# Layer 1 of a two-layer block without outputs for its 16 meta tokens

## The chip, the cores and the metric

The kernel runs on one core of a Trainium2 chip. TensorE multiplies, VectorE (DVE) and ScalarE (ACT) read its results from PSUM, GpSimd (POOL) works between tiles in SBUF, and SyncE (SP) issues most DMAs. The metric is device time in microseconds for one execution of the whole program; the figure of a kernel is the median of its runs.

## The reference

Two transformer blocks in float32, batch 1, 512 sequence tokens, width 1024. The first block has two layers and puts 16 learned meta tokens ahead of the sequence; only the sequence tokens leave it:

```python
h = concatenate([zeros(FRONT), meta_tokens, x])          # FRONT is padding
for l in range(2):
    u = rms_norm(h, ln_mix[l])
    (aq, ak, av, bq, bk, bv, cq, ck, cv, dq, dzf, dzb, di, dg, gz) = split_in(u @ w_in[l])
    y_a = windowed_sink_attention(...)      # 128-token band, meta keys, a sink
    y_b = axial_rope_attention(...)         # normalised and rotated q, k; all keys
    y_c = differential_attention(...)       # two softmaxes per head, one taken from the other
    y_d = hgrn2_bidirectional(...)          # gated linear recurrence, both directions
    gate = sigmoid(gz).reshape(B, L, 4, 1024)
    merged = sum(gate[:, :, n] * (y_n @ w_branch[l, n]) for n in range(4))
    h = h + merged @ w_out[l]
    u = rms_norm(h, ln_ffn[l])
    h = h + (silu(u @ w_ffn_gate[l]) * (u @ w_ffn_up[l])) @ w_ffn_down[l]
return rms_norm(h, ln_final)[:, META_END:]               # sequence tokens alone
```

The second block (a gated delta rule in two directions, a Fourier mix, a convolutional FFN, a context of 256 tokens) takes that output.

## The kernel before

The 528 tokens of block 1 (padding is never computed) lie in five tiles, `TOK`: tile 0 holds the 16 meta tokens, tiles 1 to 4 hold 128 sequence tokens each. Every engine has one program, written out in order by hand for setup, layer 0, layer 1 and the second block, and semaphores join them; within a layer each program runs through norm, projections, attention, gates, recurrence, merge, out, FFN norm and FFN.

**Weights** come as one stream of pieces (512 KB, or 128 KB in the merge) that SP loads in order into three slots (`weights_sync`). ScalarE rounds a piece to fp32r (`weights_hi`), GpSimd takes the rest (`weights_lo`), three pieces ahead of TensorE, and each product is three matmuls: hi x hi, hi x lo, lo x hi (`multiply`). Where features come out (`features_tensor`: qkT, recT, gate, branch, up) 128 x 128 weights stand in the array and the tokens stream past in two halves of 264 columns (`HALVES`). Where tokens come out (`tokens_tensor`: tok, recV, out, down) a tile of tokens stands, 16 or 128 columns of it, and 512 or 256 columns of weights stream past; the five tiles have a PSUM bank each. Plain float32 matmuls, in attention and recurrence, appear as two instructions each.

**Attention.** `groups` lists the query tiles: 5 for the windowed attention a, 5 for the rotary one b, 10 for the differential one c (two heads at a time). A group has four score turns, a softmax (largest of 528, exponential with its sum), a normalisation, and two (c) or four (a, b) value turns, in which TensorE transposes probabilities and multiplies. `attention_turns` alternates units of the c stream with units of the other stream: a, between whose first units the five `rope` turns stand, then b. `with_gates` spreads the first 20 gate products, as 40 halves of 24 matmuls, evenly over these turns; ScalarE copies a half out, and SP stores each gate to DRAM (`gate_store_sync`). All engines follow this one order.

**Recurrence.** 14 levels and a last one of the diagonal (`level_groups`) alternate with 8 state steps (`MARCH`) and the other 12 gates. A level multiplies tiles 1 to 4, and tile 0 too where its width is under 16. Then each tile's output is made (`recurrence_tensor`), normalised over all 20 head tiles, gated and transposed.

**Merge, out, FFN.** Per branch and 128 features: a gate is loaded back (`gate_load_sync`), ScalarE takes its sigmoid, TensorE multiplies the branch, VectorE multiplies and adds. `out` and `down` add into h, the residual, which ScalarE's queue stores to DRAM at the start of each layer and after the last one (`store_residual`), and loads again (`out_scalar`, `inputs_scalar`). The second block reads tiles 1 to 4 of it.

A trace shows the products by line 185, the transposes by line 188, for all stages.

Of the kernel before, what the change touches and what calls it, by code (L numbers as in the profile page):

```python
# [16 lines left out]
P = 128  # L17
# [42 lines left out]
HALVES = [(0, HALF), (HALF, L)]  # L60
TWO = [(0, 512), (512, T2)]
# [162 lines left out]
class Kernel:  # L224
# [105 lines left out]
    def halves(self, key):  # L330
        return self.view(key, P, 0, 1024).rearrange("p (s t) -> p s t", s=2)[:, :, 0:HALF]
# [98 lines left out]
def gate_store_sync(k, l, g):  # L430
    sp = k.sp
    sp.wait_ge(*k.emptied(("gate", l, g, 1)))
    sp.dma_start(k.t["scratch_gate"][g], k.mixers[l]["raw_gate"][:, g % 2, :]).then_inc(
        *k.up(f"gate_stored_{g % 2}", l, g, step=16))


def gate_load_sync(k, l, br, b):
# [6 lines left out]
    sp.dma_start(k.mixers[l]["gate"][:, g % GATES_IN, :], k.t["scratch_gate"][g]).then_inc(  # L444
# [10 lines left out]
def gate_tensor(k, l, g, s):  # L455
# [4 lines left out]
    a, b = HALVES[s]  # L460
# [9 lines left out]
def gate_scalar(k, m, g, s):  # L470
    ac, l = k.ac, m["l"]
    key = ("gate", l, g, s)
    a, b = HALVES[s]
# [99 lines left out]
def rms_scalar(k, n):  # L573
# [3 lines left out]
    for t, (i, first, rows) in enumerate(n["tiles"]):  # L577
        ac.wait_ge(*k.now("squared"))
        ac.activation(junk[0:rows, 0:D], n["source"](i), ACT.Square,
                      accum_out=squares[0:rows, i:i + 1]).then_inc(*k.up("squared"))  # L580
# [39 lines left out]
def norm_scalar(k, n):  # L620
# [3 lines left out]
    def normed(t):  # L624
        i, first, rows = n["tiles"][t]
        ac.wait_ge(*k.at("rms_rate", n["tag"]))
        if t >= 2:
            ac.wait_ge(*k.full(("norm", n["tag"], t - 2, 1)))
        ac.activation(n["normed"][0:rows, t % 2, :], n["source"](i), ACT.Copy,
                      scale=n["squares"][0:rows, i:i + 1]).then_inc(*k.up("normed", n["tag"], t))  # L630
# [331 lines left out]
def groups(kind):  # L962
    return [(i, g) for i in range(NT) for g in range(2 if kind == "c" else 1)]
# [19 lines left out]
def kind_units(kind):  # L983

    count = len(groups(kind))
    for n in range(count + 1):
# [5 lines left out]
        if n:  # L992
            unit = unit + [("normalise", kind, n - 1)]
            for j in range(len(heads_out(kind, groups(kind)[n - 1][1]))):
                yield unit + [("values", kind, n - 1, j)]
                unit = []


def attention_turns():


    def differential():
        yield from kind_units("c")
        yield [("sub_norm", "c"), ("turn_branch", "c")]

    def windowed_then_rotary():
        yield from alternate(kind_units("a"), ([("rope", i)] for i in range(NT)))
        yield [("turn_branch", "a")]
        yield from kind_units("b")
# [18 lines left out]
def valued(k, a, n, j):  # L1028

    last = len(heads_out(a["kind"], groups(a["kind"])[n][1])) - 1  # L1030
# [3 lines left out]
def group_before(k, m, a, n, back):  # L1034
# [6 lines left out]
    return other, len(groups("a")) + n - back  # L1041


def last_head(a, n):
    return len(heads_out(a["kind"], groups(a["kind"])[n][1])) - 1
# [5 lines left out]
def scores_tensor(k, m, a, n, u):  # L1051
    pe, kind = k.pe, a["kind"]
    i, g = groups(kind)[n]
# [21 lines left out]
def metas_tensor(k, a, n):  # L1075

    pe, kind = k.pe, a["kind"]
    i, g = groups(kind)[n]
# [18 lines left out]
def scores_vector(k, m, a, n, u):  # L1097
    ve, kind = k.ve, a["kind"]
    i, g = groups(kind)[n]
# [32 lines left out]
def metas_of(k, a, n):  # L1132

    metas = (*a["at"], "metas", n)
    rows = TOK[groups(a["kind"])[n][0]][1]
# [4 lines left out]
def scores_scalar(k, m, a, n, u):  # L1140
# [3 lines left out]
    rows = TOK[groups("b")[n][0]][1]  # L1144
# [12 lines left out]
def group_rows(a, n):  # L1157
    i, g = groups(a["kind"])[n]
# [150 lines left out]
def values_vector(k, m, a, n, j):  # L1309
# [11 lines left out]
    if j == last:  # L1321
# [7 lines left out]
        else:  # L1329
            if a["kind"] == "b" and n == 0:  # L1330
                for t in range(NT):
# [85 lines left out]
def branch_ready(k, m, kind):  # L1417
# [6 lines left out]
    return k.emptied((l, kind, "out", len(groups(kind)) - 1))  # L1424


def branch_tensor(k, m, kind, ring, banks):
# [3 lines left out]
    for t, first, rows in TILES:  # L1431
# [14 lines left out]
def branch_vector(k, m, kind):  # L1446
    for t in range(0, NT, 2):
# [12 lines left out]
def attention_tensor(k, m):  # L1460
# [3 lines left out]
    for name, kind, *where in attention_turns():  # L1464
# [14 lines left out]
def attention_vector(k, m):  # L1479
# [3 lines left out]
    for name, kind, *where in attention_turns():  # L1483
# [11 lines left out]
        elif name == "sub_norm":  # L1495
            square = m["score_c"][:, 0, :, :].rearrange("p u t -> p (u t)")[:, 0:NT * MIX].rearrange("p (n d) -> p n d", d=HD)
            y = m["y_c"][:, :, :].rearrange("p i (h d) -> p (i h) d", d=HD)
            ve.wait_ge(*k.emptied((l, "c", "out", len(groups("c")) - 1)))
# [8 lines left out]
def attention_scalar(k, m):  # L1507
# [3 lines left out]
    for name, kind, *where in attention_turns():  # L1511
# [28 lines left out]
def recurrence_turns():  # L1540
    levels = ([("level", i)] for i in range(len(STEPS) + 1))
    states = ([("state", step)] for step in range(len(MARCH)))
# [203 lines left out]
def level_groups(i):  # L1746
# [11 lines left out]
def level_tensor(k, m, i):  # L1758
# [6 lines left out]
    for x, (chunks, half) in enumerate(level_groups(i)):  # L1765
# [13 lines left out]
def level_done(k, l, i):  # L1779

    return k.full((l, "level", i, len(level_groups(i)) - 1))
# [38 lines left out]
def level_vector(k, m, i):  # L1820
# [10 lines left out]
    for x, (chunks, half) in enumerate(level_groups(i)):  # L1831
# [20 lines left out]
def recurrence_tensor(k, m):  # L1852
# [3 lines left out]
    for name, at, *half in recurrence_turns():  # L1856
# [7 lines left out]
    for n in range(NT):  # L1864
# [17 lines left out]
def recurrence_vector(k, m):  # L1882
# [4 lines left out]
    for name, at, *half in recurrence_turns():  # L1887
# [12 lines left out]
    for n in range(NT):  # L1900
# [21 lines left out]
def recurrence_scalar(k, m):  # L1922
# [4 lines left out]
    for name, at, *half in recurrence_turns():  # L1927
# [6 lines left out]
    ac.wait_ge(*k.full((l, "outer", len(MARCH) - 1)))  # L1934
    for d in range(2):
        ac.activation(rec["tail"][d][:, :, :], rec["decay"][d][:, :, :], ACT.Exp).then_inc(*k.up("tail_decay", l, d))
    for n in range(0, NT, 2):
# [12 lines left out]
def merge_tensor(k, m):  # L1950
# [12 lines left out]
def in_halves(x):  # L1963
    return x.rearrange("p (s t) -> p s t", s=2)


def merge_scalar(k, m):
    ac, l = k.ac, m["l"]
    for mark in k.ends(("recurrence", l)):
        ac.wait_ge(*mark)  # L1970
    for br in range(4):
        if br:
            ac.wait_ge(*k.full(("piece", k.index[("branch", l, br - 1, KD - 1), 0])))
        ac.activation(m["branch"][0][:, :, :], m["yT"][:, 2 * br:2 * br + 2, :], ACT.Copy).then_inc(*k.up("branch_hi", l, br))
        for b in range(KD):
            g = br * KD + b
            tile = m["gate"][:, g % GATES_IN, :]
# [3 lines left out]
    for b in range(KD):  # L1981
# [3 lines left out]
        ac.activation(k.uT[0][:, b, :], m["merged"][:, b, :], ACT.Copy).then_inc(*k.up("merged_hi", l, b))  # L1985


def merge_vector(k, m):
    ve, l = k.ve, m["l"]
    for mark in k.ends(("recurrence", l)):  # L1990
        ve.wait_ge(*mark)
    for br in range(4):
        for b in range(KD):
# [6 lines left out]
            ve.tensor_tensor(in_halves(out), in_halves(m["gate"][:, g % GATES_IN, :]), k.halves(("piece", branch)),  # L2000
                             ALU.mult).then_inc(*k.read(("piece", branch)))
            if br:
                ve.wait_ge(*k.emptied(("piece", branch)))
                ve.tensor_tensor(m["merged"][:, b, :], m["merged"][:, b, :], out, ALU.add).then_inc(*k.up("merged", l, br, b))


def merge_pool(k, m):
    po, l = k.po, m["l"]
    for mark in k.ends(("recurrence", l)):
        po.wait_ge(*mark)  # L2010
    for br in range(4):
# [3 lines left out]
        po.tensor_tensor(m["branch"][1][:, :, :], m["yT"][:, 2 * br:2 * br + 2, :], m["branch"][0][:, :, :].bitcast(F32),  # L2015
# [3 lines left out]
    for b in range(KD):  # L2019
        po.wait_ge(*k.at("merged_hi", l, b))  # L2020
        po.tensor_tensor(k.uT[1][:, b, :], m["merged"][:, b, :], k.uT[0][:, b, :].bitcast(F32),
# [1901 lines left out]
```

## Time and profile before

| | |
|---|---|
| median of 3 runs | 4933.22 us (4921.31 to 4942.25) |
| profiled execution | 4926.24 us, span 4924.7 us, mean granted TensorE clock 0.863 |
| TensorE busy | 4092.6 us, 83% of the span, 22548 matmuls |
| its weight loads | 3313.0 us, 67% |
| VectorE, ScalarE, GpSimd | 1434.2, 1387.9, 1289.4 us (29, 28, 26%) |
| DMA | 321.23 MB, mean 65 GB/s |
| chain that ended last | PE 4%, DVE 3%, POOL 1%, ACT 1% of the span |

Busy is the time in which an engine has at least one instruction of its own under way; a matmul overlaps the next, so that its duration is longer than the distance to the next one's start. The granted clock is a share of 2.4 GHz, 0.5 being 1.2 GHz. Layer 0 of block 1 ends near 1525 us, layer 1 near 3016 us, the rest is the second block. In the form `128*16 128x512` the standing operand has 128 rows and 16 columns, and 512 columns stream past it.

### The profile page before, as it was taken

How to read it: one execution, taken by the hardware profiler on the slowest of the kernel's cores; microseconds unless marked ns; L12 is line 12 of the kernel's file. 1: busy time of each engine (PE TensorE's matmuls, PEld its weight loads, DVE VectorE, ACT ScalarE, POOL GpSimd, SP SyncE). 2: the span in 40 equal slices, each digit the busy share in tenths (PEclk: the TensorE clock that was granted, in tenths of full speed). 3: DMA queues.
4: the chain of work that ended last, by engine and by line, in shares of the span. 5: the costliest groups of instructions: out<-in, count | busy, mean ns of one | idle time of the engine just before them, and what ended most of it. 6: DMA issues, size and time to landing. Idle time of an engine off the chain costs nothing. (4 is left out here: it accounts for less than half of the span.)

```text
span 4924.7 us, 54244 instructions
## 1 busy us (share of the span) xinstructions
PE 4092.6 (83%) x22548; PEld 3313.0 (67%) x22548; DVE 1434.2 (29%) x2514; ACT 1387.9 (28%) x2351; POOL 1289.4 (26%) x1172
## 2 busy tenths in 40 slices
PE   5699879769997689879779998558989979796998
PEld 4477668759976467668759974136777665575776
DVE  1333235420000343235420000233334332123641
ACT  2223232332212223332333210222343331223222
POOL 3111021244533111021245531002212310333553
PEclk9777788889998778789889999768988979998999
DMA  5011011232323011111232324400100001231332
GB/s 173 21 37 40 26 59 53 86 110 82 91 77 99 21 39 40 33 59 52 80 116 74 91 77 146 143 30 20 32 18 18 20 18 48 73 98 52 90 91 77
DMA packets 141905, 321.23 MB, mean 65 GB/s; under 512 B 47897, under 2 KB 59545, under 8 KB 141401
## 3 DMA queue, kind: packets, MB, share of 16 engines
q1 hardware_dynamic: 122160, 279.24, 18.8%
q10 hardware_dynamic: 19500, 38.52, 2.3%
q8 instruction: 179, 2.93, 0.2%
q14 instruction: 66, 0.54, 0.0%
HBM read 288.10 MB, written 33.92 MB: 65 GB/s over the span
## 5 line engine op out<-in xcount | busy, mean ns | idle before, releaser
L194 POOL TENSOR_TENSOR weights_lo<-weights,weights_hi 128x1024 fp32r<-128x1024 f32 (+1 forms) x422 | 906.0, 2148 | 2395.6 <-ACT weights_hi L191 2395.6
L185 PE MATMUL psum<-uT_hi,weights_hi 128*128 128x264 f32 x2816 | 881.9, 313 | 48.1 <-issue 20.1
L185 PE MATMUL psum<-uT_hi,weights_lo 128*128 128x264 f32 x2816 | 861.4, 306 | 0.0
L185 PE MATMUL psum<-uT_lo,weights_hi 128*128 128x264 f32 x2816 | 856.8, 304 | 0.0
L191 ACT ACTIVATE weights_hi<-weights 128x1024 fp32r<-128x1024 f32 (+1 forms) x422 | 404.9, 960 | 1115.9 <-PE psum L185 812.3
L185 PEld LDWEIGHTS psum<-uT_hi,weights_hi 128*128 128x128 f32 x2816 | 594.9, 211 | 90.8 <-issue 60.6
L185 PEld LDWEIGHTS psum<-uT_hi,weights_lo 128*128 128x128 f32 x2816 | 595.7, 212 | 0.0
L185 PEld LDWEIGHTS psum<-uT_lo,weights_hi 128*128 128x128 f32 x2816 | 593.0, 211 | 0.0
L185 PE MATMUL psum<-hT,weights 128*128 128x512 f32 (+1 forms) x736 | 268.6, 524 | 7.0 <-DVE hT L194 5.9
L185 PE MATMUL psum<-weights_hi,middle_hi 128*16 128x512 f32 (+1 forms) x616 | 244.9, 398 | 11.3 <-POOL middle_lo L194 11.3
L185 PE MATMUL psum<-weights_hi,middle_lo 128*16 128x512 f32 (+1 forms) x616 | 244.6, 397 | 0.0
L185 PE MATMUL psum<-weights_lo,middle_hi 128*16 128x512 f32 (+1 forms) x616 | 244.1, 396 | 0.0
L185 PEld LDWEIGHTS psum<-hT,weights 128*128 128x128 f32 x736 | 141.3, 195 | 125.4 <-issue 117.9
L185 PE MATMUL psum<-weights_hi,uT_hi 128*128 128x512 f32 (+3 forms) x400 | 151.7, 379 | 66.8 <-POOL uT_lo L194 35.5
L191 ACT ACT_TABLE_LOAD x120 | 154.0, 1283 | 105.0 <-PE psum L185 60.8
L194 DVE TENSOR_TENSOR middle_work<-middle_work,psum 128x528 f32<-128x528 f32 x44 | 31.0, 704 | 494.2 <-PE psum L185 494.2
L185 PE MATMUL psum<-qkT 32*128 32x512 f32 (+6 forms) x480 | 151.9, 449 | 6.4 <-ACT tok L191 2.0
L185 PE MATMUL psum<-u2T_hi,weights_hi 128*128 128x512 f32 x352 | 140.6, 400 | 14.9 <-POOL weights_lo L194 7.7
L194 DVE TENSOR_TENSOR h<-h,psum 128x512 f32<-128x512 f32 (+1 forms) x40 | 27.4, 686 | 427.7 <-PE psum L185 427.7
L185 PE MATMUL psum<-weights_hi,uT_lo 128*128 128x512 f32 (+3 forms) x400 | 151.9, 380 | 0.0
L185 PE MATMUL psum<-weights_lo,uT_hi 128*128 128x512 f32 (+3 forms) x400 | 150.7, 377 | 0.0
L185 PEld LDWEIGHTS psum<-weights_hi,middle_hi 128*16 128x16 f32 (+1 forms) x616 | 108.4, 176 | 48.1 <-POOL middle_lo L194 12.2
(420 smaller groups left out, 6977.7 us busy)
## 6 DMA issues: line engine op xcount, KB each, us to landing
weights<-in_stream SPq DMA_DIRECT2D x443, 512.0 KB, 3.7
scratch_gate<-yT SPq DMA_DIRECT2D x64, 264.0 KB, 2.1
gate<-scratch_gate SPq DMA_DIRECT2D x64, 264.0 KB, 3.5
scratch_h<-h ACTq DMA_DIRECT2D x16, 512.0 KB, 5.0
weights<-in_stream SPq DMA_DIRECT2D x64, 128.0 KB, 3.0
h<-scratch_h ACTq DMA_DIRECT2D x12, 512.0 KB, 5.4
scratch<-scratch_row ACTq DMA_DIRECT2D x8, 528.0 KB, 11.5
bias_c<-scratch ACTq DMA_DIRECT2D x8, 464.0 KB, 5.0
```

The costliest lines, as they stand in the source:

```text
L185: return self.engine.matmul(*a, **k) if self.engine else SILENT
L191: return self.engine.activation(*a, **k) if self.engine else SILENT
L194: return self.engine.tensor_tensor(*a, **k) if self.engine else SILENT
```

## The change

Layer 1 keeps its projections for all 528 tokens, so that the meta tokens remain as keys, values and states. From the queries on it computes for tokens 16 to 527 alone: `first_token(1)` is 16, `tiles_of(1)` leaves out tile 0, and `halves_of_layer(1)` gives two halves of 256 columns in place of 264. Four attention groups go (two of c, one each of a and b), the last state step, tile 0 in the levels and in the recurrence's outputs, and tile 0 of out, of the FFN norm, of down, and of the stores and loads of h. Gates, merge and up go over 512 columns. Layer 0 and the second block are as they were. Every function that listed tiles takes the layer as an argument now; of the edits that repeat a pattern one or two stand here.

```diff
+def first_token(l):
+    return META if l == DEPTH - 1 else 0
+def tiles_of(l):
+    return TILES[1:] if first_token(l) else TILES
+def halves_of_layer(l):
+    a = first_token(l)
+    middle = (a + L) // 2
+    return [(a, middle), (middle, L)]
...
-    sp.dma_start(k.t["scratch_gate"][g], k.mixers[l]["raw_gate"][:, g % 2, :]).then_inc(
+    sp.dma_start(k.t["scratch_gate"][g][:, first_token(l):L], k.mixers[l]["raw_gate"][:, g % 2, first_token(l):L]).then_inc(
...
-    sp.dma_start(k.mixers[l]["gate"][:, g % GATES_IN, :], k.t["scratch_gate"][g]).then_inc(
+    sp.dma_start(k.mixers[l]["gate"][:, g % GATES_IN, first_token(l):L], k.t["scratch_gate"][g][:, first_token(l):L]).then_inc(
...
-    a, b = HALVES[s]
+    a, b = halves_of_layer(l)[s]
...
-def groups(kind):
-    return [(i, g) for i in range(NT) for g in range(2 if kind == "c" else 1)]
+def groups(kind, l):
+    return [(i, g) for i, _, _ in tiles_of(l) for g in range(2 if kind == "c" else 1)]
...
-    for t, first, rows in TILES:
+    for t, first, rows in tiles_of(l):
...
+def steps_of(l):
+    return len(MARCH) - (1 if first_token(l) else 0)
...
-    states = ([("state", step)] for step in range(len(MARCH)))
+    states = ([("state", step)] for step in range(steps_of(l)))
...
-        return [(chunks, half) for chunks in SELF_CHUNKS for half in range(2)]
+        return [(chunks, half) for chunks in SELF_CHUNKS[1 if first_token(l) else 0:] for half in range(2)]
...
-    return [(chunks, half) for chunks in LEVEL_CHUNKS for half in range(2) if not (chunks == (0,) and w >= META)]
+    return [(chunks, half) for chunks in LEVEL_CHUNKS for half in range(2) if not (chunks == (0,) and (w >= META or first_token(l)))]
...
-    for n in range(NT):
+    for n, _, _ in tiles_of(l):
...
-                features_tensor(k, i, lambda kt, x, y: columns_of(m["branch"], kt, x, y), HALVES)
+                features_tensor(k, i, lambda kt, x, y: columns_of(m["branch"], kt, x, y), halves_of_layer(l))
...
-        tokens_tensor(k, ("out", l, nb), lambda kt, first, rows: columns_of(k.uT, kt, first, first + rows), TILES)
+        tokens_tensor(k, ("out", l, nb), lambda kt, first, rows: columns_of(k.uT, kt, first, first + rows), tiles_of(l))
...
-    f["norm"] = norm_spec(k, sp, f"ffn{l}", TILES, lambda i: k.h[0:TOK[i][1], i, :], k.uT, k.c["gain_ffn"][:, l, :], None)
+    f["norm"] = norm_spec(k, sp, f"ffn{l}", tiles_of(l), lambda i: k.h[0:TOK[i][1], i, :], k.uT, k.c["gain_ffn"][:, l, :], None)
...
-            features_tensor(k, x, lambda kt, a, b: columns_of(k.uT, kt, a, b), HALVES)
+            features_tensor(k, x, lambda kt, a, b: columns_of(k.uT, kt, a, b), halves_of_layer(l))
...
-        tokens_tensor(k, ("down", l, nb), lambda kt, first, rows: columns_of(f["middle"], kt, first, first + rows), TILES)
+        tokens_tensor(k, ("down", l, nb), lambda kt, first, rows: columns_of(f["middle"], kt, first, first + rows), tiles_of(l))
...
-def store_residual(k, stage):
-    for i, (first, rows) in enumerate(TOK):
+def store_residual(k, stage, l):
+    for i, first, rows in tiles_of(l):
```

## Rows read from the trace of the kernel before

**Rows 1.** Windows: stretch, us, busy of PE, PEld, DVE, ACT, POOL, clock, DMA, GB/s

```profile
1640.40:1717.30 76.90, 39.95 (x193) 26.58 (x194) 34.81 (x91) 23.34 (x44) 3.85 (x2) 0.65 0.03 11
1717.30:2024.10 306.80, 274.53 (x1431) 215.59 (x1429) 122.89 (x217) 89.10 (x221) 33.08 (x14) 0.77 0.12 37
2024.10:2135.20 111.10, 87.90 (x496) 74.14 (x496) 17.23 (x28) 30.57 (x67) 9.51 (x5) 0.78 0.14 43
2235.50:2384.50 149.00, 144.22 (x1153) 138.01 (x1154) 88.14 (x227) 37.65 (x63) 22.79 (x11) 0.89 0.17 55
2572.60:2598.40 25.80, 7.68 (x41) 6.55 (x41) 6.63 (x12) 20.47 (x30) 12.99 (x11) 0.60 0.08 21
2598.40:2860.70 262.30, 259.38 (x2113) 259.17 (x2114) 15.50 (x22) 70.81 (x89) 131.18 (x66) 0.99 0.30 87
2860.70:3015.20 154.50, 154.50 (x660) 112.46 (x660) 6.17 (x9) 20.17 (x19) 47.95 (x20) 0.99 0.23 68
```

**Rows 2.** TensorE's waits in layer 1's attention: us in total, times, longest

```profile
PE psum L188 <- DVE tok L194: 34.9, 5, 8.2
PE psum L188 <- ACT score_ab L191: 16.9, 4, 6.0
```

**Rows 3.** Timeline, down product of layer 1: start, us, what

```profile
3008.12 0.40 PE L185 MATMUL psum<-weights_hi,middle_hi 128*16 128x512 f32 x1
...
3009.50 0.40 PE L185 MATMUL psum<-weights_hi,middle_hi 128*128 128x512 f32 x1
```

**Rows 4.** Chain that ended last: down product of the second block

```profile
4777.10 126.12 PE psum L185 x528
```

**Rows 5.** Timeline, TensorE: up product of layer 1, then its token projections

```profile
2605.89 0.29 PE L185 MATMUL psum<-uT_hi,weights_hi 128*128 128x264 f32 x1
...
2611.74 0.29 PE L185 MATMUL psum<-uT_hi,weights_hi 128*128 128x264 f32 x1
...
1625.44 0.28 PE L185 MATMUL psum<-weights_hi,uT_hi 128*128 128x256 f32 x1
...
1631.10 0.28 PE L185 MATMUL psum<-weights_hi,uT_hi 128*16 128x256 f32 x1
```

**Rows 6.** Groups by form in the attention: busy us, mean ns, idle before

```profile
L185 PE MATMUL psum<-qkT 32*128 32x512 f32 x64 | 39.2, 693 | 0.0
...
L185 PE MATMUL psum<-qkT 32*16 32x512 f32 x16 | 10.8, 761 | 2.0 <-ACT tok L191 2.0
...
L191 ACT ACTIVATE score_c<-score_c,stat_c 16x528 f32<-16x528 f32 x8 | 5.8, 724 | 8.1 <-DVE stat_c L197 8.1
...
L188 PE MATMUL psum<-ident,y_c 16*128 16x16 f32 x2 | 0.4, 272 | 6.9 <-DVE y_c L200 6.9
```

**Rows 7.** Windows, instructions on uT_hi alone: as rows 1 without the DVE column

```profile
1717.30:2024.10 306.80, 116.90 (x448) 96.45 (x448) 0.00 (x0) 0.00 (x0) 0.77 0.12 37
2024.10:2135.20 111.10, 29.64 (x128) 24.46 (x128) 0.00 (x0) 0.00 (x0) 0.78 0.14 43
```

**Rows 8.** Windows, TensorE alone: a level with and one without the small chunk

```profile
2323.75:2327.40 3.65, 3.65 (x41) 1.00 0.44 132
2334.94:2338.26 3.32, 3.32 (x34) 1.00 0.39 114
```

**Rows 9.** Timeline, TensorE: recurrence outputs of tile 0 and of tile 1

```profile
2396.74 1.03 PE L185 MATMUL psum<-states,tail 128*16 128x128 f32 x4 [9.21 <-DVE tail L194]
...
2399.73 1.22 PE L185 MATMUL psum<-states,tail 128*128 128x128 f32 x4
```

**Rows 10.** Timeline, ScalarE: squares of the FFN norm

```profile
2573.57 1.04 ACT L191 ACTIVATE normed_ffn<-h 16x1024 f32<-16x1024 f32 x1
...
2574.73 1.06 ACT L191 ACTIVATE normed_ffn<-h 128x1024 f32<-128x1024 f32 x1
```

**Rows 11.** Timeline, ScalarE's queue: stores of h at layer 1's two ends

```profile
1528.16 4.42 ACTq L221 DMA_DIRECT2D scratch_h<-h  x5
...
3016.03 3.37 ACTq L221 DMA_DIRECT2D scratch_h<-h  x5
```

More of the change, by code:

```diff
@@ L1040, in group_before @@
     other = m["kinds"]["a"]
-    return other, len(groups("a")) + n - back
+    return other, len(groups("a", a["l"])) + n - back
 def last_head(a, n):
-    return len(heads_out(a["kind"], groups(a["kind"])[n][1])) - 1
+    return len(heads_out(a["kind"], groups(a["kind"], a["l"])[n][1])) - 1
 SCORE_BANKS, OUT_BANKS = range(4), {"c": 4, "a": 5, "b": 5}
@@ L1143, in scores_scalar @@
         return
-    rows = TOK[groups("b")[n][0]][1]
+    rows = TOK[groups("b", a["l"])[n][0]][1]
     key = (*a["at"], "score", n, u)
@@ L1157, in group_rows @@
 def group_rows(a, n):
[L1158 removed]
+    i, g = groups(a["kind"], a["l"])[n]
     rows = TOK[i][1]
@@ L1330, in values_vector @@
             if a["kind"] == "b" and n == 0:
-                for t in range(NT):
+                for t, _, _ in tiles_of(a["l"]):
                     ve.wait_ge(*k.full((a["l"], "branch", "a", t)))
@@ L1423, in branch_ready @@
         return k.at("gated", l)
-    return k.emptied((l, kind, "out", len(groups(kind)) - 1))
+    return k.emptied((l, kind, "out", len(groups(kind, l)) - 1))
 def branch_tensor(k, m, kind, ring, banks):
@@ L1446, in branch_vector @@
 def branch_vector(k, m, kind):
-    for t in range(0, NT, 2):
+    for t in [t for t, _, _ in tiles_of(m["l"]) if t % 2 == 0]:
         key = (m["l"], "branch", kind, t)
@@ L1463, in attention_tensor @@
         pe.wait_ge(*mark)
-    for name, kind, *where in attention_turns():
+    for name, kind, *where in attention_turns(l):
         a = m["kinds"].get(kind)
@@ L1482, in attention_vector @@
         ve.wait_ge(*mark)
-    for name, kind, *where in attention_turns():
+    for name, kind, *where in attention_turns(l):
         a = m["kinds"].get(kind)
@@ L1510, in attention_scalar @@
         k.ac.wait_ge(*mark)
-    for name, kind, *where in attention_turns():
+    for name, kind, *where in attention_turns(l):
         a = m["kinds"].get(kind)
@@ L1779, in level_done @@
 def level_done(k, l, i):
-    return k.full((l, "level", i, len(level_groups(i)) - 1))
+    return k.full((l, "level", i, len(level_groups(i, l)) - 1))
 def factors_vector(k, m, i):
@@ L1830, in level_vector @@
         factors_vector(k, m, i + 1)
-    for x, (chunks, half) in enumerate(level_groups(i)):
+    for x, (chunks, half) in enumerate(level_groups(i, l)):
         key = (l, "level", i, x)
@@ L1855, in recurrence_tensor @@
         pe.wait_ge(*mark)
-    for name, at, *half in recurrence_turns():
+    for name, at, *half in recurrence_turns(l):
         if name == "level":
@@ L1886, in recurrence_vector @@
     factors_vector(k, m, 0)
-    for name, at, *half in recurrence_turns():
+    for name, at, *half in recurrence_turns(l):
         if name == "level":
@@ L1899, in recurrence_vector @@
     y = m["y"][:, :, :].rearrange("p i (h d) -> p (i h) d", d=HD)
-    for n in range(NT):
+    for n, _, _ in tiles_of(l):
         ve.wait_ge(*k.emptied((l, "recurred", n)))
@@ L1926, in recurrence_scalar @@
     factors_scalar(k, m, 0)
-    for name, at, *half in recurrence_turns():
+    for name, at, *half in recurrence_turns(l):
         if name == "state":
@@ L1999, in merge_vector @@
             ve.wait_ge(*k.now("merged"))
-            ve.tensor_tensor(in_halves(out), in_halves(m["gate"][:, g % GATES_IN, :]), k.halves(("piece", branch)),
+            ve.tensor_tensor(in_halves(out, l), in_halves(m["gate"][:, g % GATES_IN, :], l), k.halves(("piece", branch), l),
                              ALU.mult).then_inc(*k.read(("piece", branch)))
@@ L2048, in out_vector @@
     for nb in range(2):
-        for t, first, rows in TILES:
+        for t, first, rows in tiles_of(l):
             key = ("out", l, nb, "tile", t)
@@ L2061, in residual_marks @@
 def residual_marks(k, name, l):
-    return [k.emptied((name, l, nb, "tile", t)) for nb in range(2) for t, _, _ in TILES]
+    return [k.emptied((name, l, nb, "tile", t)) for nb in range(2) for t, _, _ in tiles_of(l)]
 def ffn_layout(k, sp, l):
@@ L2126, in ffn_vector @@
             ve.wait_ge(*k.full(("piece", pieces[x])))
-            ve.tensor_tensor(in_halves(work), in_halves(work), k.halves(("piece", pieces[x])), ALU.mult).then_inc(
+            ve.tensor_tensor(in_halves(work, l), in_halves(work, l), k.halves(("piece", pieces[x]), l), ALU.mult).then_inc(
                 *k.read(("piece", pieces[x])))
     for nb in range(2):
-        for t, first, rows in TILES:
+        for t, first, rows in tiles_of(l):
             key = ("down", l, nb, "tile", t)
@@ L2152, in ffn_pool @@
     k.leave(("ffn", l), "pool")
-def store_residual(k, stage):
-    for i, (first, rows) in enumerate(TOK):
+def store_residual(k, stage, l):
+    for i, first, rows in tiles_of(l):
         k.ac.dma_start(k.t["scratch_h"][first:first + rows, :], k.h[0:rows, i, :]).then_inc(*k.up("h_stored", step=16))
@@ L2298, in inputs_scalar @@
         ac.wait_ge(*mark)
-    for i, (first, rows) in enumerate(TOK):
+    for i, first, rows in tiles_of(DEPTH - 1):
         ac.dma_start(h[0:rows, i, :], t["scratch_h"][first:first + rows, :]).then_inc(*k.up("h_loaded", step=16))
```

77 lines of the change are left out of this document (41 added, 36 removed).

## Prediction

> **What bounds the kernel now.** I read the page first (busy shares, the 40 slices), then cut layer 1 of block 1 into stretches with the windows view, then asked for the waits of TensorE in its attention, the rows by form, and single matmuls on the timeline. The page says that TensorE is busy 83% of the span and no other engine above 29%. The chain that ended last covers only the last tenth of the span, in the second block, and says nothing of layer 1. So layer 1 has to be judged stretch by stretch.
>
> [rows 1] are seven of them. The up and down products (262.3 and 154.5 us) have TensorE busy 99 and 100% of the time at a granted clock of 0.99, that is 2.4 GHz almost throughout: every matmul taken out there shortens the kernel. The recurrence (149.0 us) is busy 97% at 0.89. The attention is another thing: its opening (76.9 us) is half idle, and the two stretches behind it are busy 89 and 79% at a clock of 0.77 and 0.78, so about half of that time is at 1.2 GHz. The norm before the FFN is 70% idle. [rows 2] say what TensorE waits for in the attention: 34.9 us for five results of VectorE in `tok`, which are the five rope turns of the opening, and 16.9 us for four exponentials of ScalarE. After the opening TensorE is the one that is late most of the time.
>
> **The change part by part.** The sum is made against the profiled execution's own 4926.24 us (span 4924.7 us and 1.5 us around it). The median of the three runs shown is 4933.22, 7 us above it.
>
> *Down.* A matmul streams the 512 columns of the weights whether 16 or 128 tokens sit in the array. In [rows 3] six matmuls for the 16 meta tokens start at 3008.12 and the next tile at 3009.50: 1.38 us, 0.230 us each. The change drops 2 halves x 22 slices x 3 products = 132 of the 660: 132 x 0.230 = 30.4 us. The second block has the same product over four tiles with weights of the same size: 528 matmuls in 126.12 us [rows 4], against 154.5 us here, 28.4 us less. I take 30. That row also answers what would be late next: the 22 weight pieces, now 5.6 us apart, reach TensorE in time there, with the same copies on ScalarE and GpSimd.
>
> *Out.* 2 x 8 x 3 = 48 matmuls of the same form: 11.0 us.
>
> *Up.* All 44 pieces x 48 matmuls stay, with 256 instead of 264 columns. In [rows 5] 48 matmuls over 264 columns take from 2605.89 to 2611.74, 0.1219 us each; 48 over 256 columns, in the projections, take 5.66 us, 0.1179 each, though there the weights move and the tokens stand. 2112 x 0.0040 = 8.4 us. The bound below is nothing, if the standing operand sets the pace in this order of operands.
>
> Here a rule speaks against me. In the up stretch weight loads are busy 259.17 of 262.3 us, in the down stretch only 112.46 of 154.5 [rows 1]. The Trainium skill ("Perfetto Trace Analysis", section Identifying the Most-Contended Engine) says to judge TensorE by the busy share of its weight loads and not of its matmuls, and "TensorE: Matmul & The Clock Gate", section LDWEIGHTS, has a load cost by its columns alone. By that the up stretch is bound by loads that the change leaves alone, and its term would be 0 instead of 8.4 us. By the rows it is not so: the 256-column matmuls with 128-column loads came 0.004 us closer together.
>
> *Merge.* 4 x 8 x 2 x 2 x 3 = 384 matmuls with 8 columns fewer: 1.5 us. Its gate rows shrink by 3% on both DMA and ScalarE; SP stores and loads as many of them, in the same places.
>
> *Attention.* Four groups of twenty go: two of differential, one of windowed, one of rotary attention. A meta group costs VectorE and ScalarE as much as a full one (the exponentials over 16 rows take 724 ns) and TensorE nearly as much in the scores (761 against 693 ns) [rows 6]. The lower bound is what TensorE spends on the forms with 16 rows of queries: sixteen groups in that view, from 10.8 to 0.4 us, sum 36 us. The upper bound is that all units cost alike. The order is alternating units of two streams: 61 units of c beside 87 of a, rope and b; after the change 49 beside 71. The five ropes still hold the first ten pairs, so the opening stays. Of the 51 pairs behind it, 39 are left, and of the 26 units of b alone, 22. The 306.8 us of the pairs hold 116.9 us of gate matmuls, the 111.1 us of the end 29.6 [rows 7], and these stay. (306.8 - 116.9) / 51 x 12 = 44.7 and (111.1 - 29.6) / 26 x 4 = 12.5 make 57 us; 3% fewer columns in the gates, 146.5 / 36 x 40 = 163 us with the opening's four halves, add 5: 62 us. I take 50: the 36 of work, the 5, and some 10 of the idle time, since TensorE idles 32.3 + 23.2 us behind the opening [rows 1], in the chains of twenty groups. The 40 half gates come once in 3.8 turns instead of 4.7, so one more may fall into the opening, where the rope hides it.
>
> *Recurrence.* The small chunk goes from eight levels. A level with it takes 3.65 us, one without it 3.32 [rows 8]: 8 x 0.33 = 2.6. The last state step, six small matmuls at the stretch's mean of 149.0 / 1153 = 0.13 us, is 0.8, and 24 half gates x 24 x 0.004 are 2.3. Together 6, at least 0 if VectorE (59% busy) sets the pace. Behind it the output of the first tile goes: from 2396.74 to 2399.73 [rows 9], at the head of a chain that nothing covers, 3 us.
>
> *Norm and copies.* ScalarE squares one tile fewer, 1.16 us [rows 10], and normalises one fewer ahead of the first transposes; of this I count 2 together, 1 to 4. ScalarE issues four stores of h instead of five, twice: 4.42 / 5 and 3.37 / 5 us [rows 11]; with a load in the second block 1.5 us, at least 0, as only the wait for the last landing may count.
>
> Edits that only carry the layer number along cost nothing: they make no instruction. No wait is added and no step moved; layer 0 and the second block are as before.
>
> Sum: 30 + 11 + 8.4 + 1.5 + 50 + 6 + 3 + 2 + 1.5 = 113.4 us; 4926.2 - 113.4 = 4812.8. Halfway between the profiled run and the median the start is 4930, so I say **4816 us**, 2.3% less.
>
> **The rivals.**
> (a) Loads set the pace where tokens or features move over standing weights: nothing for up, merge and all gates. 113.4 - 8.4 - 1.5 - 5 - 2.3 leaves 96: 4833 us. For it: the 259.17 us. Against it: [rows 5].
> (b) The attention gives only part of the 36 us, because its groups are tied by chains over four engines and the gates fill what is freed. With 20 us there, 4846 us. For it: the clock is lowest, 0.65, in the stretch that waits most [rows 1], so filling waits is worth something there. Against it: the chains removed are whole ones.
> (c) The down product comes to wait for weights, whose pieces are due every 5.6 us instead of 7.0: its 30 us are lost, 4846 us. Against it [rows 4].
> (d) Slower than before: the attention's clock. With fewer scores between waits the clock may sit at 1.2 GHz there. TensorE is busy 402 us in the three stretches at 0.76 on average [rows 1]; all at 0.5 it would need 611, 209 us more, and the kernel ends near 5025 us. It decides against the change when that average falls below 0.59 (402 x (0.76 / 0.593 - 1) = 113). Against it: the gates, long dense runs, become a larger share of the turns.
> (e) More than I count: units cost alike and the denser gates lift the clock: 62 us or more there, 4800 us or less.
> (f) The change does not do what it says, a later wait takes back nearly everything: nothing in layer 1 has slack of 113 us, and the second block starts on ScalarE's store of h, which comes earlier by what layer 1 saves.
>
> **How the numbers follow.** Mine 0.70; (a) 0.08, (b) 0.08, (c) 0.02, (d) 0.03, (e) 0.07, (f) 0.02. The bounds of the terms: least 36 + 0 + 2.5 + 0 + 10.5 + 1 + 0 + 28.4 + 0 = 78, that is 4848 us; most 62 + 7 + 3 + 1.5 + 11 + 4 + 8.4 + 30.4 + 2 = 129, that is 4797. Runs of the kernel before lie from 5 us below to 16 us above the profiled one. So the range is 4790 to 4856 us, which takes in (a), (b), (c) and most of (e). A measurement can tell about 0.5%, 25 us. All but (d) and (f) are faster by more: faster 0.95, within 0.5% 0.02, slower 0.03.
>
> **What would show it.** Down: 528 matmuls in 122 to 126 us. Up: 48 matmuls in 5.66 us a piece (5.85 speaks for (a)). Attention, from the first scores to the first product of the recurrence: 445 us instead of 495, an opening still near 77 us, a clock near 0.77. Out: 96 matmuls a half, 22.3 us when warm. Recurrence 143 us. The second block unchanged within a few us. I am wrong if the attention's three stretches shrink by under 30 us, or if their clock drops below 0.7.

## The result, and the profile after

Four runs of the changed kernel have a median of 4787.16 us (4782.38 to 4803.96) against 4927.27 us for four of the kernel before: a ratio of 0.972, 95% interval 0.9683 to 0.9757. The change makes the kernel faster by 140 us where 113 were forecast, and the median lies 2.8 us below the low end of the range, 4790 us. The parts that were taken out gave roughly what was forecast for them; the attention gave more, through the clock of the work that stays, which its term left out.

The execution that left the profile is the longest of the four: 4803.96 us, span 4802.5, which is 122.2 us less than the span before. Its windows, in the stretches and columns of [rows 1]:

```profile
1638.51:1722.97 84.46, 51.12 (x218) 37.39 (x218) 39.00 (x91) 25.91 (x47) 6.21 (x3) 0.64 0.06 19
1722.97:1988.48 265.51, 238.22 (x1244) 192.59 (x1242) 93.83 (x166) 74.10 (x175) 30.56 (x13) 0.78 0.12 39
1988.48:2080.67 92.19, 76.07 (x445) 67.82 (x445) 15.37 (x23) 28.51 (x62) 9.53 (x5) 0.78 0.15 51
2180.30:2321.20 140.90, 136.60 (x1074) 131.68 (x1075) 86.97 (x204) 36.91 (x63) 22.81 (x11) 0.90 0.18 57
2489.84:2513.50 23.66, 7.62 (x33) 6.42 (x33) 6.24 (x10) 17.84 (x25) 12.35 (x9) 0.61 0.11 39
2513.50:2770.14 256.64, 253.79 (x2112) 253.58 (x2112) 15.15 (x22) 70.09 (x89) 130.65 (x66) 0.99 0.29 89
2770.14:2894.30 124.16, 124.16 (x528) 100.11 (x528) 4.82 (x7) 20.13 (x19) 47.99 (x20) 0.99 0.28 85
```

A stretch runs from a stage's first matmul to the next stage's; the recurrence is cut 3 us before the end of its last gate and out right behind its last matmul, in both kernels. Against [rows 1] the three of the attention go from 494.8 to 442.2 us, although the opening holds one half gate more and grows by 7.6. The other stretches, cut in the same way, complete the account:

| stretch | before | after | gain | forecast |
|---|---|---|---|---|
| attention | 494.8 | 442.2 | 52.6 | 50 |
| recurrence | 149.0 | 140.9 | 8.1 | 6 |
| its outputs, to the merge | 41.5 | 37.6 | 3.9 | 3 |
| merge | 87.9 | 84.2 | 3.7 | 1.5 |
| out | 58.7 | 46.8 | 11.9 | 11 |
| FFN norm | 25.8 | 23.7 | 2.1 | 2 |
| up | 262.3 | 256.6 | 5.7 | 8.4 |
| down | 154.5 | 124.2 | 30.3 | 30 |
| all else | 3650.2 | 3646.3 | 3.9 | 1.5 |

TensorE's waits in the attention answer to [rows 2]: the ropes' wait is still there, that of the transposes for exponentials (line 205 now) is down from 16.9 to 2.0 us in this execution. A wait of 5.6 us is another one: a product (line 202) that starts when ScalarE has copied earlier scores out of PSUM.

```profile
PE psum L205 <- DVE tok L211: 31.2, 5, 8.3
...
PE psum L202 <- ACT score_ab L208: 5.6, 1, 5.6
...
PE psum L205 <- ACT score_ab L208: 2.0, 2, 1.2
```

ScalarE's timeline shows why that copy came late: ahead of it stood the rounding of a gate's weights, which waited 4.38 us for its DMA.

```profile
2006.92 1.06 ACT L208 ACTIVATE weights_hi<-weights 128x1024 fp32r<-128x1024 f32 x1 [4.38 <-DMA weights<-in_stream]
2007.88 2.04 ACT L208 ACTIVATE score_ab<-psum 128x512 f32<-128x512 f32 x4
```

In the up product, two starts 48 matmuls apart on the timeline (start, us, what) give 5.71 us a piece, 0.1189 a matmul, where [rows 5] had 5.85 and 0.1219:

```profile
2521.74 0.28 PE L202 MATMUL psum<-uT_hi,weights_hi 128*128 128x256 f32 x1
...
2527.45 0.28 PE L202 MATMUL psum<-uT_hi,weights_hi 128*128 128x256 f32 x1
```

This account adds up to the forecast within 9 us, so it does not by itself say why the median is 140 us down. Two things could: that this one execution is a long one, or that something else is missing. The experiments take that up first.

### The profile page after: what moved, and what is told of

It reads as the page before. It is cut to its first block and busy times, and to the rows that moved or that the text cites. A ratio compares the mean times of both kernels' runs of the same rounds, so it can differ in the third digit from the quotient of the medians.

```text
span 4802.5 us, 53063 instructions
## 1 busy us (share of the span) xinstructions
PE 3996.3 (83%) x22050; PEld 3264.4 (68%) x22050; DVE 1402.6 (29%) x2428; ACT 1366.9 (28%) x2297; POOL 1287.6 (27%) x1170
## 5 line engine op out<-in xcount | busy, mean ns | idle before, releaser
L202 PE MATMUL psum<-uT_hi,weights_hi 128*128 128x264 f32 (+1 forms) x2816 | 874.7, 311 | 47.2 <-issue 20.0
L202 PE MATMUL psum<-uT_hi,weights_lo 128*128 128x264 f32 (+1 forms) x2816 | 856.2, 304 | 0.0
L202 PE MATMUL psum<-uT_lo,weights_hi 128*128 128x264 f32 (+1 forms) x2816 | 850.8, 302 | 0.0
L202 PE MATMUL psum<-weights_hi,middle_hi 128*128 128x512 f32 (+1 forms) x572 | 227.2, 397 | 11.2 <-POOL middle_lo L211 11.2
L202 PE MATMUL psum<-weights_hi,middle_lo 128*128 128x512 f32 (+1 forms) x572 | 226.7, 396 | 0.0
L202 PE MATMUL psum<-weights_lo,middle_hi 128*128 128x512 f32 (+1 forms) x572 | 226.3, 396 | 0.0
L202 PEld LDWEIGHTS psum<-hT,weights 128*128 128x128 f32 x736 | 140.9, 194 | 125.0 <-issue 117.4
L208 ACT ACT_TABLE_LOAD x120 | 154.0, 1283 | 107.6 <-PE psum L202 61.3
L211 DVE TENSOR_TENSOR middle_work<-middle_work,psum 128x528 f32<-128x528 f32 (+1 forms) x44 | 30.6, 696 | 489.3 <-PE psum L202 489.3
L202 PE MATMUL psum<-qkT 32*128 32x512 f32 (+8 forms) x432 | 140.4, 459 | 6.2 <-issue 2.0
L214 POOL TENSOR_SCALAR delta_r_k<-head_ktok,column 128x128 f32<-128x128 f32 x96 | 56.0, 605 | 318.3 <-PE psum L202 318.3
L202 PE MATMUL psum<-u2T_lo,weights_hi 128*128 128x512 f32 x352 | 139.1, 395 | 0.0
```

What stands on the lines that cost most here:

```text
L202: return self.engine.matmul(*a, **k) if self.engine else SILENT
L208: return self.engine.activation(*a, **k) if self.engine else SILENT
L211: return self.engine.tensor_tensor(*a, **k) if self.engine else SILENT
L214: return self.engine.tensor_scalar(*a, **k) if self.engine else SILENT
```

## The experiments

A reading used throughout: the busy time of TensorE times its granted clock is the attention's work in microseconds at 2.4 GHz; the rest of the stretch is idle. Windows rows below are the whole attention of layer 1 unless said otherwise; columns as in [rows 1].

**Both kernels again, unaltered.**

> The changed kernel again, unaltered. Its first profile had 4803.96 us, 122.3 us under the profiled kernel before, while the medians lie 140 us apart. Theory one: the first profile was a long execution of this kernel, and the executions differ only in stretches whose clock moves between its two levels (attention, projections' ends, second block); then the median here is 4784 to 4797 us, ratio 0.972 to 0.976, a second profile differs from the first in those stretches, and up (256.6 us) and down (124.2 us) repeat within 1 us. Theory two: the change saves some 18 us somewhere that the first profile does not show; then every new profile is near 4785 and layer 1 is shorter in it by that much, in the same stretch each time.

> The kernel before against itself: ratio 1.000 within 0.003. Its second profile tells how far the stretches of one kernel differ between executions: theory one has up 262.3 and down 154.5 us again within 1 us, and the attention, the recurrence and the second block off by some us each way, 10 to 20 us together.

The changed kernel: 4789.16 us, 0.9711 (0.9687 to 0.9735). The kernel before: 4921.31 us, 0.9986 (0.9971 to 1.0001). Theory one holds. Up took 256.6 and 256.3 us in the two profiles of the changed kernel, and from the start of down to the second block's first matmul it was 132.7 us in both; what differs is the attention, and the second block (1889.0 instead of 1899.6 us). The kernel before:

```profile
1633.23:2128.21 494.98, 403.00 (x2118) 316.94 (x2118) 174.69 (x336) 142.94 (x332) 46.48 (x21) 0.75 0.10 34
```

and the changed one:

```profile
1643.43:2077.64 434.21, 355.31 (x1903) 289.10 (x1904) 148.13 (x280) 128.21 (x284) 46.32 (x21) 0.78 0.12 39
```

The two profiles of the kernel before agree on 495 us at 0.75. In the changed kernel the clock moved.

**The attention alone, and all but the attention.** In one, only `groups` reads the short list of tiles; in the other it alone keeps the full one (the edit shown):

```diff
 def groups(kind, l):
-    return [(i, g) for i, _, _ in tiles_of(l) for g in range(2 if kind == "c" else 1)]
+    return [(i, g) for i, _, _ in TILES for g in range(2 if kind == "c" else 1)]
```

> The kernel before, with the four attention groups of the meta tokens in layer 1 left out and nothing else (the meta tokens' rows of the attention outputs stay at the zeros that they are set to, so their outputs are not the reference's; the output of the sequence tokens does not read them). Prediction's step: 50 us less, of which 5 are the narrower gates that this run does not have, so 45 us, ratio 0.991. Rival (b): groups tied by chains, 20 us or less, ratio 0.996 or more. Rival (e): units cost alike, 57 us, 0.988. The first profile of the change has its three attention stretches at 442.2 instead of 494.8 us, which would leave some 48 for this run.

> The changed kernel with the four attention groups of the meta tokens put back (computed, and not used). If the parts add up: the change's own time plus the run above's gain, so 4787 + 46 = 4833 us, 0.982 of the kernel before (down 30, out 12, recurrence and its end 12, up 6, merge 4, gates 4 to 5, norm 2, stores 1). If a part of the gain exists only together with the attention's (denser turns at a higher clock), the two parts sum to less than the change: this run would be at 4850 us or more.

The attention alone: 4858.09 us, 0.9854 (0.9831 to 0.9876), by this ratio 72 us less. All but it: 4858.55 us, 0.9851 (0.9828 to 0.9875), 73 us less. The two add up to the whole change, 145 against 142 us in the run beside them. The 4833 us expected for the second run was missed, and 4850 or more was named as the sign that the parts do not add up; but both went by 46 us for the attention. With its 72 the parts give 4787 + 72 = 4859. The second is near the prediction's terms for it (68 us with the gates' 5). The first is not: 72 us without the narrow gates, where 45 were forecast and 57 was the bound above.

```profile
1648.11:2071.63 423.52, 347.00 (x1910) 283.34 (x1910) 148.08 (x283) 128.59 (x284) 46.33 (x21) 0.80 0.12 40
```

```profile
1641.60:2133.38 491.78, 395.79 (x2111) 307.50 (x2112) 173.70 (x333) 142.66 (x332) 46.47 (x21) 0.75 0.10 34
```

With the groups the clock is 0.75 for the third time, without them 0.80.

**Is the clock chance, or narrow gates, or neither?** Two more runs of the change, one with gate products, copies and stores over all 528 tokens (`HALVES` in `gate_tensor` and `gate_scalar`), one unaltered:

> The changed kernel with its gate products, their copies and stores over all 528 tokens again (two halves of 264 columns), all else as in the change. The attention alone gave 71 us in the profile, with wide gates, and the whole change 53 and 61 us in its two. Theory one: that is chance of the clock, and 64 half gates of 24 matmuls, 8 columns more each, cost 0.003 us a matmul: 5 us more in all, 4790 to 4795 us, attention 437 to 445 us. Theory two: narrower gates cost the attention clock; then the attention is near 423 us here at 0.80 and the kernel at 4775 us or less.

> The changed kernel unaltered, a third profile. Its layer 1 attention took 442.2 us at 0.75 and 434.2 us at 0.78 in the two profiles, against 494.9 and 495.0 in the two of the kernel before, and two kernels with wide gates had 421 and 424 us at 0.80. If the clock of the attention is chance within 0.75 to 0.80 in any of these, this one lies anywhere from 420 to 445 us; if narrow gates cost clock, it is 430 us or more again.

Wide gates: 4785.43 us, 0.9727 (0.9689 to 0.9765); unaltered: 4785.59 us, 0.972 (0.9699 to 0.9741).

```profile
1630.63:2051.40 420.77, 343.64 (x1903) 280.37 (x1904) 146.92 (x280) 128.18 (x284) 46.29 (x21) 0.80 0.12 40
```

```profile
1639.41:2063.95 424.54, 349.76 (x1903) 284.49 (x1904) 147.61 (x280) 128.55 (x284) 46.34 (x21) 0.79 0.12 40
```

The third profile has 0.79 with narrow gates, so their width is not what sets it, and the 5 us that they save are too little to be seen in these times. In the recurrence their width may show: from its first matmul to the first of its outputs layer 1 took 158.1 us with wide gates, at a clock of 0.87, and 150.8 to 151.7 us in the three profiles of the change, at 0.89 to 0.91 (layer 0's recurrence, the same in all these kernels, took 155.2 to 159.8). Without the four groups the attention lies between 421 and 442 us in five profiles, at 0.75 to 0.80; with them it had 0.75 each time. Some of it is chance, some is not.

**What lifts it: the spacing of the gates.** The number of gates that stand in the attention is one constant; the others go to the recurrence.

```diff
-GATES, GATES_EARLY = 4 * KD, 20
+GATES, GATES_EARLY = 4 * KD, 24
```

> The changed kernel with 24 of the 32 gates in the attention of both layers instead of 20 (8 instead of 12 in the recurrence): one half gate in 3.2 turns instead of 3.8 in layer 1, in 3.9 instead of 4.7 in layer 0. Theory one, the gain of the attention above the removed work is the clock, which denser gates lift: layer 0's attention, until now 0.73 to 0.75, comes to about 0.78, layer 1's from 0.75 and 0.78 to 0.80 or more; the attention then takes the 8 half gates (23 us at full clock) in nearly its old time (layer 1 some 434, layer 0 some 500 us), each recurrence is some 20 us shorter, and the kernel is near 4750 us. Theory two, the clock differs by chance between executions and density has no part: 0.74 and 0.76 again, the attention is 20 to 25 us longer in each layer, and the kernel stays at 4780 to 4795 us.

> The changed kernel with 16 gates in the attention of both layers and 16 in the recurrence: one half gate in 4.8 turns in layer 1, which is the spacing of the kernel before, and in 5.9 in layer 0. Theory one (density lifts the clock): layer 1's attention falls back to about 0.75, layer 0's to about 0.71; layer 1's attention near 420, layer 0's near 485 us, recurrences 23 us longer, the kernel at 4805 to 4820 us. Theory two (chance): 0.76 and 0.74, attention near 408 and 472 us, the kernel near 4787 us.

With 24: 4712.79 us, 0.9579 (0.9557 to 0.96). With 16: 4802.62 us, 0.9752 (0.9727 to 0.9777). Layer 0's attention (which the change does not touch) and layer 1's, with 16 gates and then with 24:

```profile
147.09:609.01 461.92, 385.49 (x1925) 294.49 (x1926) 171.32 (x336) 135.98 (x320) 36.98 (x17) 0.71 0.09 30
1625.25:2063.01 437.76, 344.76 (x1711) 273.12 (x1712) 148.44 (x280) 121.34 (x272) 36.89 (x17) 0.72 0.09 31
```

```profile
147.92:631.79 483.87, 408.92 (x2309) 325.55 (x2310) 176.54 (x336) 150.34 (x344) 55.92 (x25) 0.80 0.13 42
1609.55:2033.16 423.61, 360.41 (x2095) 298.06 (x2096) 147.63 (x280) 134.82 (x296) 56.01 (x25) 0.83 0.14 47
```

Layer 1 does 299 us of work with 24 gates and takes 423.6 us for it; the kernel before did 302 and took 494.9. With 16 gates it does 248 and takes 437.8. Theory one named the clocks (layer 0 and layer 1: 0.78 and at least 0.80 with 24, 0.71 and 0.75 with 16), and they came at 0.80 and 0.83, 0.71 and 0.72. Its times were less good: with 24 gates the kernel came 37 us below the forecast, and with 16 the attention took 437.8 and 461.9 us where 420 and 485 were named. Against the three profiles of the change, 24 gates make the attention 17 and 10 us shorter (layers 0 and 1), although it takes in 23 us of work each time, and the recurrences 11 and 18 us.

That the groups' going matters only through the spacing is tested in the kernel before, with 24 gates and all groups:

> The kernel before (meta tokens kept) with 24 of the 32 gates in the attention instead of 20, so one half gate in 3.9 turns in both layers, which is nearly the change's spacing in layer 1 (3.8). Theory one: the spacing sets the clock whichever way it comes about; both layers come to 0.79 or 0.80 and an attention of about 485 us, as layer 0 of the changed kernel with 24 gates (0.80, 483.9 us), each recurrence loses 10 us or more, the kernel is near 4880 us, ratio 0.992. Rival: with twenty groups in layer 1 the clock stays at 0.75, since the groups' waits set it; the attention grows by some 20 us in layer 1 and the ratio is 0.997 or more.

4879.58 us, 0.9907 (0.9887 to 0.9927), where 4880 was expected. That the total fits so closely is luck in part: the recurrence of layer 1 lost 4 us, not 10. The clock is 0.80 in both layers with twenty groups:

```profile
147.44:628.05 480.61, 409.24 (x2310) 326.37 (x2310) 174.21 (x337) 150.29 (x344) 56.35 (x25) 0.80 0.13 42
1609.82:2094.73 484.91, 407.45 (x2309) 325.98 (x2310) 174.71 (x336) 150.16 (x344) 56.71 (x25) 0.80 0.13 42
```

The rival, that the groups' waits hold the clock at 0.75, has fallen. Turns (the steps in which the attention is written out) to one half gate are 189 (with the meta groups) or 153 (without) over twice the number of gates; by that, all profiles of the attention that have evenly spread gates stand in one order, but for the scatter at 3.8 and one step at 2.7:

| turns to a half gate | clock of the attention | where |
|---|---|---|
| 5.9 | 0.71 | 16 gates, layer 0 |
| 4.8 | 0.72 | 16 gates, layer 1 |
| 4.7 | 0.75, 0.75, 0.75; 0.73 to 0.75 | 20 gates with the meta groups, layer 1; layer 0 |
| 3.9 | 0.80, 0.80, 0.80 | 24 gates with the meta groups, both layers |
| 3.8 | 0.75, 0.78, 0.79, 0.80, 0.80 | 20 gates, layer 1: the change (three), attention alone, wide gates |
| 3.4, 3.2, 3.0, 2.7, 2.5 | 0.81, 0.83, 0.85, 0.83, 0.87 | 24 to 31 gates |

**How far that goes.**

> The changed kernel with 28 gates in the attention, 4 in the recurrence: one half gate in 2.7 turns in layer 1, 3.4 in layer 0. Going on in the same way: clock 0.87 and 0.83, attention 424 and 485 us again, recurrences some 10 us shorter than with 24, the kernel near 4690 us. Rival: the attention has no idle time left that a gate can fill and the recurrence now waits for VectorE without its gates: no gain over 24 gates, 4710 us or more.

> The changed kernel with 31 gates in the attention and one in the recurrence. By the trend 4675 us; if the recurrence is bound by its own chain of VectorE by then (its VectorE is busy 88 of 149 us before), it keeps above 110 us, and the kernel is equal to or slower than with 28.

Both forecasts by the trend failed: 4801.11 us, 0.9754 (0.9731 to 0.9776), and 4785.0 us, 0.972 (0.9701 to 0.9739). The clock of layer 1 held, then rose (28 gates, then 31):

```profile
1641.41:2115.29 473.88, 391.15 (x2288) 323.63 (x2288) 155.23 (x280) 140.75 (x308) 65.45 (x29) 0.83 0.15 49
```

```profile
1625.82:2098.87 473.05, 394.39 (x2431) 332.16 (x2432) 150.28 (x280) 146.00 (x317) 72.52 (x32) 0.87 0.17 54
```

But idle time is 82.7 and 78.7 us, and was 63.2 with 24 gates (423.61 - 360.41). The rival named for 28 had the right sign and was short: it said 4710 us or more, for want of idle time to fill; here the idle time grew. Layer 1's attention is 50 us longer with 28 gates than with 24: 31 us busy, since 26 us more work met a clock that no longer rose, and 20 idle. In the waits view 13 of these 20 are TensorE's wait for ScalarE, 21.4 us with 28 gates and 8.4 with 24. In 13 and 2 us of these a rounding of a gate's weights stands ahead on ScalarE and waits some 4 us for its DMA, as in the profile of the change. No run takes that wait away, so it is read from the traces and not shown by a test. The growth also speaks against idle time as what sets the clock: its share of the attention is 17 to 18% in the three profiles of the change, at 0.75 to 0.79, and 17% with 28 gates, at 0.83.

Another part of the loss lies in the stage that gives the gates away. Layer 1's recurrence, from its first matmul to the first of its outputs, with 12 gates left (the third profile of the change), 8, 4 and 1:

```profile
2164.20:2315.10 150.90, 138.25 (x1099) 133.20 (x1099) 89.86 (x206) 40.17 (x68) 23.55 (x12) 0.91 0.17 56
```

```profile
2132.98:2266.18 133.20, 118.77 (x907) 113.75 (x907) 86.06 (x206) 33.56 (x56) 13.98 (x8) 0.85 0.12 39
```

```profile
2215.82:2345.46 129.64, 114.23 (x714) 109.04 (x715) 83.33 (x206) 27.51 (x44) 4.56 (x4) 0.66 0.05 16
```

```profile
2196.93:2316.42 119.49, 104.33 (x570) 99.11 (x570) 83.42 (x206) 24.07 (x35) 0.73 (x1) 0.54 0.01 4
```

The first four gates that leave it save 18 us, the next four 3.6, although the work falls by as much (126, 101 and 75 us), because the clock falls from 0.85 to 0.66. The other rival, a recurrence bound by VectorE, is not what came: TensorE is busy 114 of 130 and 104 of 119 us there, at the lower clock. Layer 0 has the same, 0.79, 0.65 and 0.55 with 8, 4 and 1 gates left.

**Gates where TensorE waits.** Two half gates ahead of each rope turn, the other 30 behind the opening:

```diff
-    return with_gates(turns, 0, GATES_EARLY)
+    last = turns.index(("rope", NT - 1)) + 1
+    halves = [(g, s) for g in range(GATES_EARLY) for s in range(2)]
+    early, n = 2 * NT, 0
...
+        if turn[0] == "rope":
+            due = 2
+        elif i >= last:
+            rest = len(turns) - last
+            due = (i - last + 1) * (len(halves) - early) // rest - (i - last) * (len(halves) - early) // rest
...
```

> The changed kernel with two half gates put ahead of each of the five rope turns, in both layers, and the other 30 halves spread over the turns behind: 10 halves in the opening instead of 5 (layer 1) and 4 (layer 0). TensorE waits 31 us for the ropes in layer 1's opening. If the gates fill that wait, the opening grows by little and the stretch behind it loses 5 halves (15 to 20 us at its clock): 10 to 15 us less in each layer, the kernel near 4762 us. Rival: the thinner gates behind the opening lower the clock there (from 0.78 to 0.75), which takes back 10 us or more in each layer: 4780 to 4790 us.

4821.49 us, 0.9794 (0.977 to 0.9818): worse than the change by 0.7%, and worse than either theory said. The waits for the ropes fell from 31.2 to 19.5 us, but those for `score_c` rose from 13.8 to 19.6:

```profile
PE psum L205 <- DVE score_c L217: 19.6, 6, 6.3
PE psum L205 <- DVE tok L211: 19.5, 5, 4.0
```

```profile
1657.69:2106.66 448.97, 377.46 (x1903) 304.74 (x1904) 148.70 (x280) 128.55 (x284) 46.83 (x21) 0.74 0.11 38
```

Idle time is 71.5 us, 5 to 7 less than in the first two profiles of the change, at a clock of 0.74. The thinner gates behind the opening take back more than the filled waits give: there, from 84 us after the attention's start, the clock is 0.76, against 0.78 to 0.82 in the three profiles of the change. The number of gates is the same, so it is their spacing that counts and not their share of the stage's work alone. Layer 0 lost too, 519.6 us against some 500.

## Why the prediction was wrong

**The step that failed** is the attention's term: "I take 50: the 36 of work, the 5, and some 10 of the idle time". It left the clock out. Three profiles of the change average 433.6 us there ((442.2 + 434.2 + 424.5) / 3), two of the kernel before 494.9: 61.3 us. Work fell from 302 (402.4 x 0.75, and 403.0 x 0.75) to 276 us (365.4 x 0.75, 355.3 x 0.78, 349.8 x 0.79: 274, 277, 276), which at the old clock is 26 / 0.75 = 35 us; with the narrower gates in it, this is the 36 and the 5, forecast at 41. Idle time fell from 92 to 77 us: 15, forecast at 10. The clock went from 0.75 to 0.773 on average: 276 x (1/0.75 - 1/0.773) = 11 us, forecast at nothing. (The clock is given to two digits, so the 35 and the 11 could shift by some 3 us between them; their sum, 46 us of busy time, could not.) The attention alone, at 0.80, gave 72. So the upper bound of 62, "all units cost alike", was no bound: it priced the units that go at the clock of before, and did not ask what becomes of those that stay.

**The range** went wrong with it. Its lower end rested on that bound, 129 us in all, and 5 to 7 us for the scatter of the runs. The prediction had the mechanism at hand: 3.8 turns to a half gate instead of 4.7 stand in it, as a filler of waits, and the denser gates that lift the clock are rival (e), "4800 us or less", with a chance of 0.07. That rival's time is what came, 4785 to 4789 us in four medians with and without wide gates, and its clock; that units cost alike was not needed. Rival (d) priced the clock's fall; its rise had no price of its own.

**The start and the rest of the miss.** The two profiled executions of the kernel before (4926.24 and 4912.8 with 1.5 us around the span) and the three of the changed one differ by 127 us on average, the medians by 136 to 142. The attention and the small terms make up the 127; the other 9 to 15 lie within what single executions scatter, 25 us for the kernel before. Starting at 4930 was a little high: the four sets run beside the experiments have medians of 4918 to 4928. Of the 29 us between 4816 and 4787, the attention is 11, the other stretches 6 by the table, the start 3; the last 9 lie within this scatter, and no stretch was found that has them in every profile.

**What was right.** Down: 528 matmuls in 124.16 us, 30.3 us as forecast; rival (c), a wait for weights, did not appear. Out, FFN norm, recurrence and its outputs: 26.0 us, forecast 22. The recurrence's part of it, 8.1 against 6, is right by luck if the one run with wide gates can be trusted: by it the narrow gates gave some 7, forecast at 2.3, and levels and state step at most 2, forecast at 3.4. The opening kept its waits (31.2 us, was 34.9). No stretch behind gave anything back, so (f) is out; (b) had the sign of the chains wrong, since 15 us of idle time went.

**Up** gave 5.7 instead of 8.4 us: 256 columns took 0.1189 us, not the 0.1179 of the projections' form, and the first piece was 0.75 us longer. Rival (a), loads that set the pace, is refuted in the up product: weight loads are busy 253.58 of 256.64 us, as nearly always as before, and the matmuls still came closer together by the 8 columns. The Trainium skill ("Perfetto Trace Analysis", section Identifying the Most-Contended Engine) reads the busy share of the weight loads, beside the rate of useful arithmetic, as the sign of how near TensorE is to its limit; here that share stood at 99% before and after while the pace followed the moving columns, so by this run it does not tell which operand binds.

**Merge** gave 3.7 instead of 1.5 us. TensorE was busy 2.9 us less there at a clock of 0.82, and 8 columns cost more at the lower clock: among the first, slow matmuls of the up product three take 0.66 us with 264 columns and 0.64 with 256, 0.007 a matmul instead of 0.003. That this is the merge's reason is argued, not tried.

## What to carry to other kernels

Where dense and sparse work share a stage at a clock between the two levels, split its time into busy times clock, and idle; then price what goes, and also what the remaining mixture does to the clock of the work that stays. Here taking out a fifth of the sparse groups was worth 35 us in work, 15 in idle time and 11 in clock, and moving four dense gates in from the next stage of each layer, with nothing more taken out, was worth another 74 (46 in the kernel before). Look at the stage that gives the dense work away as well: with four gates left instead of eight the recurrence's clock fell from 0.85 to 0.66, and 26 us less work saved 3.6 us. Try such a spacing in steps: one constant at 16, 20, 24, 28 and 31 gave 4803, 4787, 4713, 4801 and 4785 us.

## What the runs showed of the hardware

The mean clock of the attention follows the spacing of the dense matmuls, 0.71 to 0.87, and at one spacing it still scatters by 0.04 between executions of one kernel, worth 18 us (442.2 at 0.75 against 424.5 at 0.79). The recurrence's clock falls when dense matmuls leave it, 0.91, 0.85, 0.66 and 0.54 with 12, 8, 4 and 1 gates, although TensorE is busy 104 of 119 us in the last of these. The Trainium skill ("TensorE: Matmul & The Clock Gate", part 1, The HAM clock gate) has the slow clock as the state of rest and a fast one that activity releases; the attention's clocks between 0.71 and 0.87 agree with a share of each. The same section puts the cost of the ramp below 1% of a typical kernel's span; that is the warm-up at a kernel's start. Here the clock differs within a stage (1.00 in the 3.1 us from 1934.20, 0.53 in the 5.4 us from 1804.91, both all busy): in the kernel before, the attention of layer 1 was busy 402.4 us for 302 us of work, so that this one stage paid 100 us, 2% of 4925.
